# A hybrid decoder layer on 8 cores: the order of the input projection's tiles and of the mixers behind them is changed, and the first loads are cut differently

## The chip, the cores and the metric

The kernel runs on the 8 cores of one Trainium2 chip, one program for all of them. Each core computes 64 of the 512 prompt positions (and two positions ahead of them that the convolution needs) and one of the 8 decode sequences. Nothing is exchanged between cores. The metric is the device time in microseconds (us) of the slowest core, as the median over runs.

## The reference

One layer, all in f32. Sizes: model width 2048, 512 prompt positions, 8 decode sequences of one position, feed-forward width 5632.

```python
h = rmsnorm(x, norm1); z = h @ w_in          # 2048 -> 3848 columns, split among three mixers
# A: au, av (512 each): gelu, per-group norm of v, causal 128x128 position mixing, times u
# B: bq (16 heads x 64), bk, bv (2 x 64): q and k normed per head, window of 128, sinks, bias, softmax
# C: cq, ck (4 heads x 64), cv, co (4 x 128), gates: mLSTM with running maximum, per-head norm, sigmoid(co)
x = x + concat(A, B, C) @ w_out              # 2048 -> 2048
z = rmsnorm(x, norm2) @ w_up                 # 2048 -> 11264
x = x + (silu(g) * a) @ w_down               # g, a: the halves of z behind a width-3 causal convolution
```

The keys and values of a core's window and the mLSTM over the whole prompt need h at positions that other cores own, so each core computes tiles ck and cv for all 516 columns of its x, tiles bk, bv and av for 198 of them, and everything else for its own 70.

## The kernel before

**Weights.** All weights come as 178 units of 1 MB, 128x2048 f32, in one fixed order (`IN_UNITS`, then 16 of `w_out` from `U_OUT` = 30, then 132 of the feed-forward). SP issues their loads in that order into 13 places in SBUF: 5 from the start (`ring`), 4 more when the early half of h is dead (`ring_e`, `EARLY_DONE`), 3 when its later half is (`ring_h`, `SIDE_DONE`), 1 at the end of the input projection (`ring_o`). A load waits until the unit that had its place is used (`half_used` counts finished halves). The place list gives before: 5 places until unit 17 is done, 9 until unit 21 is done, 12 until unit 29 is done, then 13.

**The split.** TensorE multiplies in fp32r, and each f32 operand is cut in a rounded upper part and the rest. So ScalarE writes the upper part of every unit's two halves (`hi_half`, line 836) and VectorE the lower (`lo_half`, line 1123), six halves ahead at most (`SPLITS`). TensorE then does upper times both parts of h, and lower times the upper part of h. The units are of four kinds of cost on TensorE: wide tiles (ck, cv), narrow tiles over 198 columns (bk, bv, av), cq over 70, and row units (bq, au, co, and everything from unit 30 on) with tokens as the stationary operand and 512 weight columns moving.

**The order by hand.** Every engine has one instruction stream, and where a mixer's step stands in it is written in tables: `PE_STEPS[u]` runs behind unit u on TensorE, `PE_MID[u]` between its halves; `ACT_STEPS[u]` behind the split of unit u + 2 on ScalarE; `DVE_MID[u]` and `DVE_STEPS[u]` on VectorE ahead of and behind the reading of tile u, both behind the lower part of unit u + 2. ScalarE reaches step u only when unit u - 1 is done, for its split of unit u + 2 waits for that. Before, the input projection has the order ck, ck, bk, bq, bq, bv, bq, bq, cq, bq, bq, cq, bq, bq, four cv, four av, four au, four co. Attention runs in two halves of 8 heads (scores0, prob0, turn0, out0, and the same with 1) with the sample's heads between (s_scores, s_prob, s_turn, s_out); its scores and softmax lie under the wide cv tiles. The mLSTM (decay, keys, values, c_scores, c_outer, c_sums, c_state, c_sample) lies behind it, under av, au and co.

**The handover.** Unit 30, the first of `w_out`, multiplies the attention part of `mix`. It needs `mix_b` (the attention result complete), then its upper part from ScalarE (`upper_mixed`) and its lower part from VectorE (`split_mixed`). Before, these stand at u = 24 and u = 25.

**The head.** x comes in four pieces of 4 chunks of 128 rows; the constants (`first`, with the norm's weight g1, eps and the identity) come on ScalarE's queue. ScalarE scales, rounds and squares the chunks, VectorE makes the lower parts and sums the squares, and `first_tiles` does units 0 and 1 chunk by chunk as the pieces come.

Of the kernel before, what the change touches and what calls it, by code (L numbers as in the profile page):

```python
# [28 lines left out]
P = 128  # L29
# [29 lines left out]
IN_UNITS = [("ck", 0), ("ck", 1), ("bk", 0), ("bq", 0), ("bq", 1), ("bv", 0), ("bq", 2), ("bq", 3), ("cq", 0), ("bq", 4), ("bq", 5),  # L59
            ("cq", 1), ("bq", 6), ("bq", 7)] + [(kind, i) for kind in ("cv", "av", "au", "co") for i in range(4)]  # L60
U_BK, U_BV, U_CV, U_AV, U_AU, U_CO, U_OUT = 2, 5, 14, 18, 22, 26, 30
# [34 lines left out]
FIRST, FIRST_N = packed([("ident", P), ("inv_d", P), ("inv_128", P), ("inv_64", P), ("ones", P), ("g1", KC), ("eps", 1), ("gate_sum", GATE_N)])  # L96
# [7 lines left out]
def hybrid_layer(nc, io):  # L104
# [33 lines left out]
    first = sb.take("first", [P, FIRST_N])  # L138
    param = sb.take("param", [P, PARAM_N])
# [100 lines left out]
    mx, sm, es = (sb.take(n, [QN, 8, 2]) for n in ("mx", "sm", "es"))  # L240
# [18 lines left out]
    def const(name):  # L259
        return first[:, FIRST[name][0]:FIRST[name][1]]  # L260
# [27 lines left out]

    raw_places = [(t[:, i, :], low[:, i, :]) for t, low, n in ((ring, low_ring, RAW), (ring_e, low_e, RAW_E), (ring_h, low_h, RAW_H),
                                                              (ring_o, low_o, 1)) for i in range(n)]  # L290
    EARLY_DONE, SIDE_DONE, OWN_DONE = half_no(U_AV, 0), half_no(U_AU, 0), half_no(U_OUT, 0)
# [27 lines left out]
    def done(n):  # L319

        return half_no(n, 1) + 1

# [4 lines left out]
    def group_bank(g):  # L327

        return 1 + 2 * (g % 2)
# [23 lines left out]
    def bank(u):  # L353

        return 2 * (tile_no(u) % 2)
# [21 lines left out]
    def store(eng, dst, src):  # L377
# [11 lines left out]
    ACT_STEPS = {1: ["norm", "gates", "gates_log"], 4: ["gates_exp"], 6: ["bias", "k_square"], 8: ["k_root", "group0"],  # L389
                 9: ["q_square0"], 10: ["q_root0"], 12: ["scores0"], 13: ["group1"], 14: ["q_square1"], 15: ["q_root1"],  # L390
                 16: ["scores1", "turn0"], 17: ["s_scores", "turn1"], 20: ["values", "decays"], 22: ["v_gelu", "c_sums"],
                 24: ["c_state", "c_square"], 25: ["group2", "v_square"], 26: ["c_root"], 27: ["u_gelu"], 29: ["group3"]}
    DVE_EARLY = {5: ["gate_rows"]}
    DVE_MID = {14: ["group1"], 15: ["q_norm1"], 16: ["s_scores"], 17: ["out0", "s_prob"]}
    DVE_STEPS = {1: ["gates"], 4: ["g_scale"], 5: ["rows_out"], 8: ["kv_norm"], 9: ["group0"], 10: ["q_norm0"], 11: ["scores0"],
                 12: ["prob0"], 15: ["scores1"], 16: ["turn0", "prob1"], 17: ["turn1", "s_turn"], 18: ["out1", "s_out"],
                 19: ["decay"], 20: ["keys"], 21: ["c_scores"], 22: ["c_outer"], 23: ["c_sample"],
                 24: ["a_wm"], 26: ["v_scale"]}
# [33 lines left out]
    def _(sp):  # L432
# [7 lines left out]
        def load_x(q):  # L440
            sp.dma_start(x[:, 4 * q:4 * q + 4, :], io["x"][:, 4 * q:4 * q + 4, :]).then_inc(s(f"x_in{q}"), 16)
# [22 lines left out]
    def _(pe):  # L464
# [88 lines left out]
        def step(name):  # L553
            if name[:5] == "group":

                g = int(name[5])
                pe.wait_ge(s("in_tok"), g + 1)
                for i in range(4):
                    mm = pe.transpose(ps[:, group_bank(g), i * NT:(i + 1) * NT], group_tok(g)[:, i * P:(i + 1) * P],
                                      ident[0:NT, 0:NT])  # L560
                mm.then_inc(s("in_turned"), 1)
            if name == "norm":
                pe.wait_ge(s("sq_total"), 1)
                for i in range(2):
# [16 lines left out]
            if name == "rows_out":  # L581
# [1116 lines left out]
```

## Time and profile before

| | |
|---|---|
| runs before | 685.19, 687.4, 688.23 us; median 687.4 |
| the profiled execution | 689.74 us |
| its span, slowest core | 688.2 us (core 7); the cores lie between 681.5 and 688.2 |
| TensorE, VectorE, ScalarE busy in the span | 94%, 83%, 69% |
| moved by DMA | 196.12 MB, 285 GB/s over the span |
| first matmul, first matmul of unit 30 | 15.1 and 235.4 us |

The span is the time from the first to the last instruction of a core; the launch lies around it. A busy TensorE is not TensorE at its peak: its records are modelled ends of pipelined matmuls, and at half the clock the same work is busy twice as long. The clock column gives the mean clock that was granted, as a share of 2.4 GHz.

### The profile page before, as it was taken

What the parts mean: (1) busy time and instruction counts of PE and PEld (TensorE: products, weight loads), DVE (VectorE), ACT (ScalarE), POOL (GpSimd) and SP (SyncE); (2) the same over time, 40 slices, a digit from 0 to 9 for tenths busy, and PEclk for the clock granted to TensorE, in tenths of its full rate; (3) what the DMA queues carried; (4) which work ended last, traced back from release to release, by engine and by line L of the source; (5) the groups of instructions that cost most, each with busy time, mean ns of one, the idle gap of its engine ahead of it and who ended that gap; (6) DMA issues with size and microseconds to landing.
All of it is one profiled execution on the core that took longest, in us unless ns stands there. A gap on an engine that the chain in (4) does not pass through costs nothing.

```text
span 688.2 us, 10988 instructions; the slowest of 8 cores (681.5 to 688.2 us)
## 1 busy us (share of the span) xinstructions
PE 644.1 (94%) x3155; PEld 438.5 (64%) x3155; DVE 569.8 (83%) x823; ACT 476.3 (69%) x663; POOL 18.9 (3%) x54
## 2 busy tenths in 40 slices
PE   1988689999999899988999999999999999999996
PEld 1956567989996466645666666666666666666663
DVE  3887869865786798979888889888999999999987
ACT  4944254521545977788777777877888888888884
POOL 0000000000100000000000000000000000000010
PEclk9999579999999999988888888889999999999999
DMA  8954267321799999999999999999999999999991
GB/s 220 348 216 150 95 230 252 116 74 62 260 340 293 275 267 335 346 344 347 334 329 344 346 347 345 330 334 340 345 349 333 331 343 348 343 338 332 343 327 50
DMA packets 28535, 196.12 MB, mean 285 GB/s; under 512 B 3602, under 2 KB 4122, under 8 KB 5174
## 3 DMA queue, kind: packets, MB, share of 16 engines
q1 hardware_dynamic: 26580, 191.46, 82.9%
q10 hardware_dynamic: 1898, 3.96, 1.8%
q8 instruction: 28, 0.46, 0.3%
q14 instruction: 29, 0.24, 0.2%
HBM read 194.14 MB, written 1.27 MB: 284 GB/s over the span
## 4 chain that ended last, share of the span: by engine, by line
PE 77%; DVE 11%; issue 4%; ACT 4%; DMA 3%; DVEq 0%; SPq 0%; ACTq 0%
PE ps L533 41%; PE ps L537 21%; PE ps L509 4%; DVE low_ring L1123 3%; DMA x<-x 3%; PE ps L517 2%; PE ps L505 2%; ACT w_hi L836 2%; PE ps L515 1%; PE ps L798 1%; DVE low_ring_h L1123 1%; PE ps L671 1%; DVE conv L1458 1%; PE ps L626 1%; DVE rs L1215 0%
## 5 line engine op out<-in xcount | busy, mean ns | idle before, releaser
L1123 DVE TENSOR_TENSOR low_ring<-ring,w_hi 128x1024 fp32r<-128x1024 f32 x166 | 195.0, 1218 | 29.7 <-ACT w_hi L836 29.3
L836 ACT ACTIVATE w_hi<-ring 128x1024 fp32r<-128x1024 f32 x166 | 167.0, 1049 | 26.0 <-PE ps L517 16.2
L533 PE MATMUL ps<-w_hi,h_hi 128*70 128x512 f32 x352 | 144.1, 410 | 2.3 <-ACT w_hi L836 2.3
L533 PE MATMUL ps<-w_hi,h_lo 128*70 128x512 f32 x352 | 143.9, 409 | 0.0
L1123 DVE TENSOR_TENSOR low_ring_e<-ring_e,w_hi 128x1024 fp32r<-128x1024 f32 x96 | 112.5, 1218 | 17.6 <-ACT w_hi L836 17.6
L836 ACT ACTIVATE w_hi<-ring_e 128x1024 fp32r<-128x1024 f32 x96 | 95.7, 1048 | 6.3 <-PE ps L517 4.2
L1123 DVE TENSOR_TENSOR low_ring_h<-ring_h,w_hi 128x1024 fp32r<-128x1024 f32 x72 | 84.5, 1218 | 5.9 <-ACT w_hi L836 5.8
L533 PE MATMUL ps<-w_hi,gate_hi 128*70 128x512 f32 x176 | 72.6, 412 | 3.8 <-DVE gate_lo L1470 2.0
L533 PEld LDWEIGHTS ps<-w_hi,h_hi 128*70 128x70 f32 x352 | 51.9, 147 | 36.4 <-issue 3.3
L836 ACT ACTIVATE w_hi<-ring_h 128x1024 fp32r<-128x1024 f32 x72 | 72.1, 1047 | 2.1 <-PE ps L537 1.9
L533 PEld LDWEIGHTS ps<-w_hi,h_lo 128*70 128x70 f32 x352 | 51.8, 147 | 33.6 <-issue 0.4
L533 PE MATMUL ps<-w_hi,gate_lo 128*70 128x512 f32 x176 | 71.7, 407 | 0.0
L509 PE MATMUL ps<-h_side,w_hi 128*128 128x396 f32 (+1 forms) x192 | 46.2, 335 | 0.0
L537 PE MATMUL ps<-low_ring,h_hi 128*70 128x512 f32 x128 | 41.5, 407 | 0.3 <-DVE low_ring L1123 0.3
L537 PE MATMUL ps<-low_ring_e,h_hi 128*70 128x512 f32 x124 | 41.1, 415 | 0.2 <-DVE low_ring_e L1123 0.2
L1458 DVE SCALAR_TENSOR_TENSOR conv<-zp,param,conv 128x68 f32<-128x68 f32 x176 | 39.0, 283 | 2.7 <-DVE conv L1458 0.5
L1035 ACT ACTIVATE z_tok<-ps,small 70x512 f32<-70x512 f32 x22 | 15.1, 685 | 37.3 <-PE ps L537 37.3
L517 PE MATMUL ps<-h_side,low_ring 128*128 128x198 f32 (+1 forms) x192 | 33.8, 274 | 6.1 <-DVE low_ring L1123 6.0
L533 PEld LDWEIGHTS ps<-w_hi,gate_hi 128*70 128x70 f32 x176 | 25.8, 147 | 19.6 <-issue 4.7
L533 PEld LDWEIGHTS ps<-w_hi,gate_lo 128*70 128x70 f32 x176 | 25.9, 147 | 14.8
L517 PEld LDWEIGHTS ps<-h_side,low_ring 128*128 128x128 f32 x192 | 29.2, 197 | 6.7 <-issue 6.7
L509 PEld LDWEIGHTS ps<-h_side,w_hi 128*128 128x128 f32 x192 | 33.0, 190 | 0.7 <-issue 0.4
(305 smaller groups left out, 960.5 us busy)
## 6 DMA issues: line engine op xcount, KB each, us to landing
ring<-units SPq DMA_DIRECT2D x81, 1024.0 KB, 13.4
ring_e<-units SPq DMA_DIRECT2D x48, 1024.0 KB, 14.8
ring_h<-units SPq DMA_DIRECT2D x36, 1024.0 KB, 16.1
ring_o<-units SPq DMA_DIRECT2D x11, 1024.0 KB, 15.6
x<-x SPq DMA_DIRECT2D x4, 1032.0 KB, 17.5
ring<-units SPq DMA_DIRECT2D x4, 512.0 KB, 17.0
param<-param ACTq DMA_DIRECT2D x1, 1187.0 KB, 7.1
bias<-bias ACTq DMA_DIRECT2D x1, 800.2 KB
```

What stands on the lines that cost most here:

```text
L505: pe.matmul(ps[:, bank(u), 0:S0], w, h_early[:, k, part, :], start=(k == 0 and part == 0), stop=False, skip_group_check=True)
L509: pe.matmul(side_out(u)[:, 0:2 * (XW - a)], w, h_side[:, k, :, a - S0:NS], start=(k == 0), stop=False, skip_group_check=True)
L515: pe.matmul(ps[:, bank(u), 0:S0], w, h_early[:, k, 0, :], start=False, stop=(k == KC - 1), skip_group_check=True)
L517: mm = pe.matmul(side_out(u)[:, 0:XW - a], w, h_side[:, k, 0, a - S0:NS], start=False, stop=(k == KC - 1), skip_group_check=True)
L533: pe.matmul(to, tokens(k, part), upper[:, i * COLS:(i + 1) * COLS], start=(start and part == 0), stop=False, skip_group_check=True)
L537: mm = pe.matmul(to, tokens(k, 0), lower[:, i * COLS:(i + 1) * COLS], start=False, stop=stop, skip_group_check=True)
L626: pe.matmul(ps[:, 5, i * NT:(i + 1) * NT], v_tok[:, j, i, 0:P], decay[:, j, i, :], start=(j == 0), stop=(j == 3))
L671: pe.matmul(ps[0:QN, 4 + a, 0:2 * NK], bq[:, 4 * i + a, 0:QN], kz[:, :, 0:NK], start=True, stop=True)\
L836: nc.scalar.activation(split_at(n, half)[0], raw(n)[:, half * HALF:(half + 1) * HALF], ACT.Copy).then_inc(s("w_hi"), 1)
L1035: nc.scalar.activation(z_tok[:, g % 2, :], ps[0:NT, g % 2, :], ACT.Copy, scale=small[:, 6:7]).then_inc(s("z_tok"), 1)
L1123: tt(lower, raw(n)[:, half * HALF:(half + 1) * HALF], upper.bitcast(F32), SUB).then_inc(s("w_lo"), 1)
L1458: o = stt(out=c, in0=zp[:, g % 2, i, b, w:w + ND], scalar=taps[:, GJ * g + b, i, w:w + 1], in1=c, op0=MULT, op1=ADD)
```

## The change

The tiles of the input projection get the order ck, ck, cv, cv, cq, cv, cq, cv, four bq, bk, four bq, bv, four av, four au, four co. All steps of the mLSTM move ahead of attention, under the cv tiles and the first bq; attention moves back, under bq, bv, av, au and co; out1 and s_out stand behind units 25 and 26, and the upper and lower part of the attention result at u = 28 and u = 29. The early half of h is dead behind unit 7, so `EARLY_DONE` is 16 finished halves instead of 36. PSUM banks are given by table. In attention, the squares of q are taken in the token layout, where ScalarE copies the rows out, with a sum over 64 (`q_sum`) on VectorE and a root of 70x8 on ScalarE, in place of a square, a matmul, a root and a reciprocal of 128x280 per half; and the exponential takes the maximum as its bias and the sum as its accumulator, one instruction for each head and key group, in place of a subtraction and a sum of 66x1552 on VectorE. In the head, x comes in five pieces (2, 2, 4, 4, 4 chunks), g1 and eps alone in `scale`, and `first` behind them on SP; norm1's mean moves behind the first half of unit 2.

```diff
-IN_UNITS = [("ck", 0), ("ck", 1), ("bk", 0), ("bq", 0), ("bq", 1), ("bv", 0), ("bq", 2), ("bq", 3), ("cq", 0), ("bq", 4), ("bq", 5),
-            ("cq", 1), ("bq", 6), ("bq", 7)] + [(kind, i) for kind in ("cv", "av", "au", "co") for i in range(4)]
+IN_UNITS = [("ck", 0), ("ck", 1), ("cv", 0), ("cv", 1), ("cq", 0), ("cv", 2), ("cq", 1), ("cv", 3), ("bq", 0), ("bq", 1), ("bq", 2),
+            ("bq", 3), ("bk", 0), ("bq", 4), ("bq", 5), ("bq", 6), ("bq", 7), ("bv", 0)] + \
+           [(kind, i) for kind in ("av", "au", "co") for i in range(4)]
-    EARLY_DONE, SIDE_DONE, OWN_DONE = half_no(U_AV, 0), half_no(U_AU, 0), half_no(U_OUT, 0)
+    EARLY_DONE, SIDE_DONE, OWN_DONE = done(IN_UNITS.index(("cv", 3))), half_no(U_AU, 0), half_no(U_OUT, 0)
-    PE_STEPS = {1: ["norm", "gates"], 5: ["rows_out"], 7: ["kv_norm"], 8: ["group0"], 9: ["q_norm0"], 11: ["scores0"],
-                14: ["q_norm1"], 15: ["scores1"], 16: ["turn0"], 17: ["turn1", "s_turn"], 18: ["out1", "s_out"], 19: ["values"],
-                20: ["keys"], 21: ["c_scores"], 22: ["c_outer", "c_sums"], 23: ["c_state", "c_sample"], 25: ["v_turn"],
-                26: ["group2", "c_norm"]}
-    PE_MID = {14: ["group1"], 16: ["s_scores"], 17: ["out0"]}
+    PE_MID = {2: ["norm"], 5: ["rows_out"], 7: ["c_scores"]}
+    PE_STEPS = {2: ["gates"], 5: ["keys"], 6: ["values0"], 8: ["values1", "c_outer"], 9: ["c_sums"], 10: ["c_state"],
+                11: ["c_sample"], 13: ["k_norm", "c_norm"], 14: ["group0"], 15: ["scores0"], 18: ["turn0", "v_own"], 19: ["group1"],
+                20: ["out0"], 21: ["scores1"], 22: ["s_scores"], 24: ["turn1", "s_turn"], 25: ["out1"], 26: ["s_out"],
+                27: ["group2", "v_turn"]}
+    ACT_STEPS = {1: ["norm"], 2: ["gates", "gates_log"], 4: ["gates_exp"], 5: ["bias", "decays"], 7: ["values0"], 8: ["values1"],
+                 10: ["c_sums"], 11: ["c_state"], 12: ["group0"], 13: ["q_root0", "k_square", "c_square"], 14: ["k_root", "c_root"],
+                 16: ["scores0"], 17: ["group1"], 18: ["q_root1"], 19: ["turn0", "v_own"], 22: ["scores1"], 23: ["s_scores"],
+                 24: ["v_gelu"], 25: ["turn1"], 26: ["group2"], 28: ["v_square", "u_gelu"], 29: ["group3"]}
+    DVE_MID = {3: ["gate_rows"], 5: ["rows_out", "decay"], 7: ["c_scores"], 16: ["scores0"], 17: ["prob0"], 19: ["turn0"],
+               22: ["scores1"]}
+    DVE_STEPS = {2: ["gates"], 4: ["g_scale"], 5: ["keys"], 7: ["v_diag"], 8: ["c_outer"], 12: ["c_sample", "q_sum0"],
+                 13: ["q_scale0"], 14: ["k_norm", "group0"], 17: ["q_sum1"], 18: ["q_scale1"], 19: ["group1"],
+                 20: ["c_norm", "out0"], 23: ["prob1", "s_scores"], 24: ["s_prob"], 25: ["turn1", "s_turn"], 26: ["out1"],
+                 27: ["s_out", "a_wm"], 29: ["v_scale"]}
...
         load_x(0)
         load_half(0, 0)
+        load_x(1)
         load_half(1, 0)
-        load_x(1)
         load_x(2)
+        load_x(3)
         load_half(0, 1)
         load_half(1, 1)
-        load_x(3)
+        load_x(4)
+        sp.dma_start(first[:], io["first"]).then_inc(s("first_in"), 16)
...
             if name in ("scores0", "scores1"):
                 i = int(name[-1])
                 act.wait_ge(s("prob_arg"), i + 1)
-                nc.scalar.activation(sx[:, 4 * i:4 * i + 4, :, :], sx[:, 4 * i:4 * i + 4, :, :], ACT.Exp)
+                for a in range(4 * i, 4 * i + 4):
+                    for v in range(2):
+                        nc.scalar.activation(sx[:, a, v, :], sx[:, a, v, :], ACT.Exp, bias=neg[:, a, v:v + 1],
+                                             accum_out=sm[:, a, v:v + 1])
...
-            if u == U_AU + 2:
+            if u == U_AU + 6:
                 upper_mixed("mix_b", slice(4, 12))
...
-            if u == U_AU + 3:
+            if u == U_AU + 7:
                 split_mixed(1, slice(4, 12))
```

## Rows read from the trace of the kernel before

**Rows 1.** Cores: span and mean granted TensorE clock.
```profile
core 0: 682.0 us, clock 0.982
core 4: 686.5 us, clock 0.983
core 7: 688.2 us, clock 0.934
```

**Rows 2.** Stages of core 0: length, busy time, clock, DMA share, GB/s.
```profile
300.00:500.00 200.00, 197.22 (x890) 119.82 (x889) 187.91 (x262) 171.81 (x238) 9.19 (x24) 1.00 1.00 341
500.00:680.00 180.00, 164.57 (x726) 95.79 (x724) 154.70 (x217) 138.45 (x191) 14.13 (x20) 1.00 0.93 319
```

**Rows 3.** Waits of core 0 from 300 to 680: total, times, longest.
```profile
ACT w_hi L836 <- DMA ring<-units: 13.1, 19, 1.7
```

**Rows 4.** Stages of core 7, columns as in rows 2.
```profile
15.10:41.00 25.90, 25.89 (x160) 25.68 (x160) 21.68 (x34) 22.73 (x34) 0.00 (x0) 1.00 0.87 304
...
41.00:235.40 194.40, 176.98 (x1088) 144.20 (x1088) 144.69 (x233) 88.51 (x131) 3.83 (x6) 0.93 0.59 193
...
69.00:90.00 21.00, 14.69 (x55) 10.93 (x55) 15.94 (x31) 7.01 (x10) 0.00 (x0) 0.59 0.33 107
...
97.00:103.00 6.00, 5.81 (x19) 3.23 (x17) 4.59 (x9) 2.52 (x4) 0.00 (x0) 0.59 0.41 164
...
310.00:460.00 150.00, 147.79 (x586) 90.28 (x587) 125.77 (x176) 117.01 (x162) 3.14 (x16) 0.81 1.00 339
```

**Rows 5.** SP's loads on core 7: start, length, queue, tile, count.
```profile
173.24 3.48 SPq L438 DMA_DIRECT2D ring_e<-units  x4
...
236.12 0.33 SPq L438 DMA_DIRECT2D ring_o<-units  x1
```

**Rows 6.** Loads of a place: count, KB each, median us to landing.
```profile
ring_e<-units SPq DMA_DIRECT2D x48, 1024.0 KB, 14.8
```

**Rows 7.** TensorE on core 7 in order of time: start, length, line, shapes.
```profile
113.35 1.09 PE L533 MATMUL ps<-w_hi,h_side 128*70 128x512 f32 x4
...
114.74 1.10 PE L533 MATMUL ps<-w_hi,h_side 128*70 128x512 f32 x4
...
173.86 1.73 PE L509 MATMUL ps<-h_side,w_hi 128*128 128x396 f32 x8
...
178.65 0.62 PE L694 MATMUL ps<-p_t,vz 128*128 128x264 f32 x2
...
235.40 0.40 PE L533 MATMUL ps<-w_hi,mix_hi 128*70 128x512 f32 x1
```

**Rows 8.** VectorE, 84 to 250, by line and shape: busy us, mean ns.
```profile
L1123 DVE TENSOR_TENSOR low_ring<-ring,w_hi 128x1024 fp32r<-128x1024 f32 x39 | 46.0, 1217 | 8.4 <-ACT w_hi L836 8.1 <-DVE mix L1117 0.3
...
L1337 DVE SCALAR_TENSOR_TENSOR sx<-ps,bias 66x388 f32<-66x388 f32 x8 | 3.9, 550 | 0.0
...
L1208 DVE TENSOR_TENSOR sx<-sx,sm 66x1552 f32<-66x1552 f32 x2 | 3.5, 1772 | 0.2
...
L1177 DVE TENSOR_TENSOR sums<-sums,ps 128x198 f32<-128x198 f32 x8 | 2.9, 360 | 0.8
...
L1306 DVE RECIPROCAL den<-den 128x280 f32<-128x280 f32 x1 | 1.9, 1905 | 0.1
...
L1307 DVE TENSOR_TENSOR num<-num,den 128x280 f32<-128x280 f32 x1 | 0.5, 450 | 0.1
```

**Rows 9.** ScalarE, the same stretch and columns.
```profile
L836 ACT ACTIVATE w_hi<-ring 128x1024 fp32r<-128x1024 f32 x38 | 38.8, 1051 | 19.3 <-PE ps L517 16.2 <-PE ps L537 3.0
...
L958 ACT ACTIVATE sx<-sx 66x1552 f32<-66x1552 f32 x2 | 3.0, 1507 | 0.0
L958 ACT ACT_TABLE_LOAD x2 | 2.6, 1283 | 14.0 <-DVE sx L1201 14.0
...
L983 ACT ACTIVATE av_junk<-ps 128x128 f32<-128x128 f32 x4 | 1.1, 274 | 0.3
...
L983 ACT ACTIVATION_READ_ACCUMULATOR av_junk<-ps 128x1 f32 x4 | 0.8, 195 | 0.0
```

More of the change, by code:

```diff
@@ L353, in bank, with read_no @@
     def bank(u):
[L355 removed]
+        return TILE_BANK[IN_UNITS[u]]
+    def read_no(kind, i):
+        return tile_no(IN_UNITS.index((kind, i))) + 1
     def squares_at(q):
@@ L389, in hybrid_layer @@
[L389 to L398, printed above, removed]
+    PE_MID = {2: ["norm"], 5: ["rows_out"], 7: ["c_scores"]}
@@ L595, in step @@
+                    mm = pe.matmul(ps[:, 7, i * NT:(i + 1) * NT], sel[:, i, :], m_row[:], start=True, stop=True)
                 mm.then_inc(s("rows_mm"), 1)
-            if name == "values":
-                pe.wait_ge(s("tile_read"), tile_no(U_CV) + 4)
-                pe.wait_ge(s("b_read"), 3)
-                for i in range(4):
+            if name in ("values0", "values1"):
+                n = int(name[-1])
+                if n:
+                    pe.wait_ge(s("v_tok"), 2)
+                else:
+                    pe.wait_ge(s("kw_made"), 1)
+                pe.wait_ge(s("tile_read"), read_no("cv", 2 * n + 1))
+                for i in range(2):
@@ L848, in squares, with h_upper @@
             nc.scalar.activation(squares_at(q), x[:, 4 * q:4 * q + 4, :], ACT.Square).then_inc(s("sq_made"), 1)
-        for q in range(4):
-            act.wait_ge(s(f"x_in{q}"), 16)
-            for k in range(4 * q, 4 * q + 4):
+        def h_upper(piece):
+            act.wait_ge(s(f"x_in{piece}"), 16)
+            for k in range(*X_PIECES[piece]):
                 g1 = const("g1")[:, k:k + 1]
@@ L1133, in sum_squares, with h_lower @@
             link(tt(at[:, 0:2, :], at[:, 0:2, :], at[:, 2:4, :], ADD))
-        dve.wait_ge(s("first_in"), 16)
-        for q in range(4):
-            dve.wait_ge(s(f"x_in{q}"), 16)
-            for k in range(4 * q, 4 * q + 4):
+        def h_lower(piece):
+            dve.wait_ge(s(f"x_in{piece}"), 16)
+            for k in range(*X_PIECES[piece]):
                 dve.wait_ge(s("h_hi"), k + 1)
@@ L1208, in softmax_scale, with exp_arg, exp_scale @@
             tt(sc, sc, t.unsqueeze(len(t.shape)).broadcast_to(list(sc.shape)), MULT).then_inc(s(prob), 1)
+        def exp_arg(sc, sk, m, n, e):
+            link(nc.vector.tensor_reduce(out=m, in_=sc, axis=AX_X, op=MAX))
+            link(tt(m, m, sk, MAX))
+            tt(e, sk, m, SUB)
+            ts(n, m, -1.0, None, MULT).then_inc(s("prob_arg"), 1)
+        def exp_scale(sc, t, e):
+            link(tt(t, t, e, ADD))
+            link(nc.vector.reciprocal(t, t))
+            tt(sc, sc, t.unsqueeze(len(t.shape)).broadcast_to(list(sc.shape)), MULT).then_inc(s("prob"), 1)
         def step(name):
@@ L1591 @@
     for name, value in (("ident", np.eye(P, dtype=f32)), ("inv_d", f32(1 / D)), ("inv_128", f32(1 / P)),
-                        ("inv_64", pair / f32(64)), ("ones", f32(1)), ("g1", chunks(norm1)), ("eps", f32(EPS)),
-                        ("gate_sum", gate_sum.reshape(P, GATE_N))):
+                        ("inv_64", pair / f32(64)), ("ones", f32(1)), ("gate_sum", gate_sum.reshape(P, GATE_N))):
         first[:, FIRST[name][0]:FIRST[name][1]] = value
+    scale = np.zeros((P, SCALE_N), f32)
+    for name, value in (("g1", chunks(norm1)), ("eps", f32(EPS))):
+        scale[:, SCALE[name][0]:SCALE[name][1]] = value
     def by_tile(v):
```

277 lines of the change are left out of this document (155 added, 122 removed).

## The prediction

> **What bounds the kernel now.** I read the cores first, then stages of a core at full clock and of the slowest one, then SP's loads, then TensorE's order of time with its idle stretches, then VectorE and ScalarE by line.
>
> The cores end within 7 us of each other, though core 7 has a lower clock than the rest [rows 1]. Core 4, at a mean clock of 0.983, is only 1.7 us faster than core 7. So something other than TensorE holds the cores at full clock. On core 0 TensorE is busy for 197 of 200 us from 300 to 500, but for 165 of 180 from 500 to 680, with the DMA engines at 341 GB/s before [rows 2]; in that stretch ScalarE waits for loads of `ring` 19 times, 13.1 us in all [rows 3]. A unit is 1.05 MB, so 341 GB/s is 3.08 us per unit. TensorE does a row unit in 2.78 us: a half starts at 113.35 and the next at 114.74 [rows 7]. From unit 30 on TensorE is therefore faster than the stream of weights. It lives on units that landed ahead, and when these are used up, the stream sets the end. That is the bound of the cores at full clock.
>
> Core 7 is granted 0.81 of the clock from 310 to 460 [rows 4]. That costs TensorE 19% of 150 us, 28 us, and it ends at 688.2. Without this loss its TensorE would be through at 660, while cores 0 and 4 end at 682.0 and 686.5 [rows 1]. So TensorE at full clock has some 22 to 26 us to spare behind unit 30; with the cap it has none, and core 7 was 1.7 us behind the stream.
>
> In the input projection the stream is held back: four places of `ring_e` are first filled at 173.2 [rows 5], and TensorE sets the pace. From 41.0 to 235.4, where unit 30 starts [rows 7], it is busy 177.0 of 194.4 us [rows 4]. It idles 17.4 us, and at a clock of 0.59 it does 14.7 + 5.8 us of its busy time [rows 4], of which 41%, 8.4 us, is lost. The work itself is 177.0 - 8.4 = 168.6 us. Some 26 us could at best be saved.
>
> **The head.** Cutting x in five pieces lets ScalarE begin when 0.5 MB is there in place of 1 MB and the constants: the first matmul moves from 15.1 to about 9 or 10. But the sets of chunks behind it wait for x, which has the same bytes ahead of it as before. x and the first two units are 6.3 MB, 21 us at the stretch's 304 GB/s [rows 4]. With ScalarE's squares ahead of the fourth piece and VectorE's sums ahead of the last piece's lower parts, four us each that before stood elsewhere, I walk the last set to an end at 39.7, where it was 41.0. Gain 1.3; bounds 0 and 3. norm1's mean and its wait move behind half of unit 2, hidden.
>
> **The input projection, TensorE.** The order of units alone changes nothing of the 168.6 us; the two matmuls over squared q go, 0.7. Up to unit 12 I find nothing TensorE would wait for: four wide tiles, each over twice the 4.8 us of a narrow one (173.86 to 178.65, [rows 7]), give VectorE and ScalarE, which need 2.4 and 2.1 us for a unit's split [rows 8, 9], time for the gates, rows and decays that stall TensorE now. Unit 12 ends at 134, adding unit by unit. Behind it narrow and row units of 4.8 and 2.78 us lie over attention, and the rule is that ScalarE does a step only behind the split of two units later. These waits come out, each as what must happen less what TensorE has to do meanwhile:
> - k_norm, behind unit 13: VectorE reads tile 12 (three of 0.36 with gaps, 1.2 [rows 8]), does c_sample (a reciprocal 1.9, three of 0.45 and small ones, 3.8) and q_sum (a third of a 66x1552 pass, 0.6); ScalarE loads the table (1.28 [rows 9]), roots, squares k: 7.4 less 2.8 is 4.6. scores0 waits another 1.1 for k_norm and group0 on VectorE.
> - turn0, behind unit 18: scores0 on VectorE (four of 0.55, a maximum 1.8, small ones: 4.5), table load and eight exponentials. None of this kind is in the trace; the nearest is the square with an accumulator, 0.27 for 128 elements with a read of 0.19, overlapping [rows 9], so 0.35 for 194, 2.8 in all, against one of 1.51 now (bounds 1.5 and 4). Then the split of unit 19 (1.9 and 1.2) and prob0 (1.77 and small, 2.3 [rows 8]): 3.4 more than TensorE has.
> - s_scores, behind unit 22: VectorE is full from prob0 on: the lower parts of five units 11.5, five tile reads 6.0, prob0 2.3, q_sum and q_scale 1.6, turn0 0.9, group1 0.4, c_norm 2.9, out0 0.3, scores1 2.1. That is 28 us, 2.4 more than TensorE has.
> - turn1, behind unit 24: maximum 2.4, table and exponentials 4.3, splits of unit 25 3.1, prob1 2.3, the sample's first step 0.5, together 12.6, against two units and s_scores: 6.7 (with rounding of the walk). Then s_turn: the sample's exponential, the split of unit 26, its scaling: 5.3. out1: 0.6.
> - unit 30 waits for `mix_lo`. From the end of v_turn: eight squares with accumulator 3.6, table and root 1.7, table and gelu 1.6, `upper_mixed` 0.6, split of unit 31 1.9 and 1.2, v_scale 1.8, `split_mixed` 0.7, 13.1 in all; TensorE has two units, 5.6: 7.4. Before, this handover is done at u = 25, five units early.
> Sum 31.5. So unit 30 starts at 39.7 + 167.9 + 31.5 = 239, against 235.4. Waits of 6 us were followed by a stretch at 0.59 of the clock now, from 69 to 90 [rows 4]; two such could cost 0 to 5 more. I take 241: TensorE reaches unit 30 5 us later (bounds: 20 us earlier if VectorE and ScalarE keep up, 9 later). The subtraction and sum that leave VectorE (four passes of 1.77, 7 us) and the square root path are in the lists above.
>
> **The stream.** `EARLY_DONE` at unit 7 opens nine places at 109 in place of 173, so the stream leads by some 4 units at 200. But a load needs a free place: 12 places and 25 units done at 199 let it come to 37, and there it stops for the waits of turn1 and s_turn until about 215. At 230 all 13 places are open, 43 units issued, landed by 239. Before, unit 42 was issued at 236.1 [rows 5], the 43rd, and a load landed 14.8 us behind its issue [rows 6], at 251; but the stream behind it was full. At 250 I have 45 units landed against 43. From there both run at 3.08 us per unit. With TensorE later by the slow clock the lead is nothing. So the stream's end moves 0 to 6 us earlier; I take 2. TensorE at full clock, 5 us later with 22 to 26 to spare, doesn't show.
>
> **The sum.** The profiled execution was 689.7, its span 688.2; 1.5 us lie around it. The runs before have a median of 687.4, which is a span of 685.9, within those of the full-clock cores. 687.4 - 2 gives 685.4, within 0.5% (3.4 us, about what a measurement of this kernel can tell from no change).
>
> **Rivals.**
> 1. *The waits behind unit 12 don't come* (engines keep up). For: VectorE is busy only 145 of 194 us [rows 4]. Against: the lists above leave it no gap from prob0 to scores1. TensorE would be at unit 30 at 209 to 220, the stream at its ceiling never, ahead by the 4 or 5 units gained, 12 to 15 us: 673 to 676.
> 2. *A capped core shows the late TensorE* (slower). A core at 0.81 has nothing to spare: 688.2 + 1.5 + 5 is 694.7, up to 698 with the slow clock. It decides if a core is capped for 150 us in most runs, and unit 30 is over 3 us late. For: cores 6 and 7 were in the profile. Against: the runs before were as fast as cores at full clock. The Trainium skill (TensorE: Matmul & The Clock Gate, The HAM clock gate) says that a limiter takes a whole die to 13/16 once a third core does dense matmuls. By that rule all four cores would come to 695; core 4 at 0.983 disagrees.
> 3. *Nothing moves*: the ceiling of 43 units at 243 and 250 is all that counts, and the stream is where it was: 687.
>
> **How the numbers follow.** The stream as forecast, with rival 3: 0.50, of which 0.12 is over 3.4 us faster and 0.04 slower. Rival 1: 0.24. Rival 2: 0.26, of which a tenth is within 3.4. Faster 0.36, same 0.37, slower 0.27. The range reaches from rival 1 to rival 2: 675 to 696; the likeliest case's own is 681 to 689.
>
> **What would show it.** TensorE without idle time from 41 to 134; waits at k_norm, turn0, turn1, s_turn and at unit 30, the last two over 4 us; unit 30 at 238 to 244; `ring_e` first filled at about 109; a stop of the loads at about 207 to 215; on cores at full clock, ScalarE waiting for `ring` late in the feed-forward as before. The prediction is wrong if unit 30 starts before 225 or the loads have no stop after 200.

## The result and the profile after

| | before | after |
|---|---|---|
| median (lowest to highest) | 687.12 us (685.19 to 688.23) | 693.03 us (691.91 to 693.8) |
| ratio, 95% interval | | 1.0081 [1.0058, 1.0103] |
| unit 30 starts, slowest core | 235.4 us | 246.7 us |
| unit 30 starts, mean of the cores | 234.7 us | 243.5 us |
| landed by 300 us, mean of the cores | 69.86 MB | 69.08 MB |

The change made the kernel slower by 0.8%. The forecast was 685.4, 0.3% faster. All ratios, here and below, leave out slow executions, in which one die ran at a lower clock than the other and over 1% longer. (The first row has four runs of each kernel. MB landed is the sum of GB/s times length over the stretches 0:42, 42:200, 200:250 and 250:300 of all eight cores, here and below.)

No core is capped now. Span and mean clock of three cores, for [rows 1]:

```profile
core 0: 685.8 us, clock 0.973
core 4: 687.7 us, clock 0.973
core 6: 690.1 us, clock 0.968
```

Stages of core 0 for [rows 2] (the last three columns are clock, DMA share, GB/s), and its waits for `ring` for [rows 3]:

```profile
200.00:250.00 50.00, 29.79 (x137) 19.24 (x136) 27.97 (x42) 32.16 (x64) 0.00 (x0) 0.80 0.71 236
250.00:300.00 50.00, 50.00 (x242) 31.50 (x240) 44.10 (x52) 37.34 (x46) 0.00 (x0) 1.00 0.96 311
300.00:500.00 200.00, 194.93 (x871) 117.82 (x870) 185.02 (x262) 171.85 (x237) 10.44 (x24) 0.99 1.00 341
500.00:680.00 180.00, 173.01 (x765) 103.31 (x764) 160.93 (x224) 144.70 (x201) 11.04 (x20) 0.99 0.95 325
```
```profile
ACT w_hi L863 <- DMA ring<-units: 6.9, 9, 1.5
```

The same stretches of core 0 before, first and second row here, which were not among the rows ahead of the prediction:

```profile
200.00:250.00 50.00, 46.87 (x264) 31.50 (x263) 38.20 (x58) 34.33 (x58) 0.00 (x0) 1.00 1.00 294
250.00:300.00 50.00, 47.70 (x211) 28.65 (x210) 42.88 (x49) 37.27 (x46) 0.00 (x0) 0.97 0.99 322
```

From 200 to 250 TensorE is busy 30 us of 50, in place of 47, and the DMA engines stand still for 29% of it. The weights pay for that by 300: 0.8 MB less have landed, as the mean of the cores. At the stream's rate that is 2.3 us, which is what lies between the two profiled executions (689.74 and 691.91 us). The medians are 5.9 us apart, and no trace shows the other 3.6. From 300 to 500 the stream is at 341 GB/s in both kernels, and from 500 on TensorE has 7 us of idle left where it had 15.

TensorE of core 6, its waits behind unit 12 (in brackets the idle time and what ended it), for [rows 7]:

```profile
145.15 1.00 PE L681 MATMUL ps<-kv_rs,first 128*128 128x198 f32 x2 [5.21 <-ACT kv_rs L962]
...
172.59 0.35 PE L713 MATMUL ps<-first,sx 66*128 66x66 f32 x1 [3.09 <-DVE sx L1262]
...
198.98 0.59 PE L705 MATMUL ps<-param,bq 128*8 128x256 f32 x2 [0.89 <-DVE sx L1397]
...
212.46 0.34 PE L713 MATMUL ps<-first,sx 66*128 66x66 f32 x1 [7.19 <-DVE s L1410]
...
219.16 0.35 PE L730 MATMUL ps<-first,s 8*128 8x8 f32 x2 [4.71 <-DVE s L1250]
...
246.71 0.67 PE L551 MATMUL ps<-w_hi,mix_hi 128*70 128x512 f32 x1 [8.31 <-DVE mix_lo L1461]
```

Stages of core 6 for [rows 4]: the first set, then up to unit 30, then stretches that follow a wait:

```profile
9.86:41.60 31.74, 28.10 (x160) 26.22 (x161) 24.14 (x39) 25.47 (x39) 0.00 (x0) 1.00 0.95 311
...
41.60:246.70 205.10, 174.28 (x1085) 144.86 (x1085) 142.51 (x241) 96.07 (x163) 3.83 (x6) 0.92 0.60 203
145.10:152.00 6.90, 6.85 (x21) 4.43 (x22) 5.66 (x11) 3.87 (x7) 0.00 (x0) 0.56 0.93 350
172.50:182.00 9.50, 9.41 (x57) 9.41 (x58) 8.95 (x18) 6.13 (x14) 0.00 (x0) 0.68 0.13 50
```

SP's loads on core 6, for [rows 5] (`x4` is four loads between the first start and the last end):

```profile
111.88 3.38 SPq L453 DMA_DIRECT2D ring_e<-units  x4
...
198.18 26.21 SPq L453 DMA_DIRECT2D ring_e<-units  x4
224.48 0.42 SPq L477 DMA_DIRECT2D x_tok<-x_tok  x1
228.63 10.17 SPq L453 DMA_DIRECT2D ring<-units  x4
238.96 0.33 SPq L453 DMA_DIRECT2D ring_o<-units  x1
251.34 0.33 SPq L453 DMA_DIRECT2D ring<-units  x1
```

The last two of the four loads from 198.18 on, one by one, and for the kernel before, on core 7, the load behind the one into `ring_o`:

```profile
205.35 0.33 SPq L453 DMA_DIRECT2D ring_e<-units  x1
...
224.06 0.33 SPq L453 DMA_DIRECT2D ring_e<-units  x1
```
```profile
238.40 0.33 SPq L438 DMA_DIRECT2D ring<-units  x1
```

The waits came where the forecast put them: 29.4 us behind unit 12, forecast 31.5. `ring_e` is filled at 112. Then the loads stop twice: from 205 to 224, and from 239 to 251. The second stop ends with the load of unit 43, which takes the place that unit 30 gives up. It is issued at 251.34, and in the kernel before at 238.40. That is later by 12.9 us, though unit 30 starts only 11.3 us later: it begins at half the clock (see the clock under "Why the prediction was wrong"), and its place is free 4.6 us behind its start in place of 3.0.

### The profile page after: what moved, and what is told of

Its sections match the earlier page's. It is cut to its first block, busy times and chain, and to the rows that moved or that the text cites. A ratio compares the mean times of both kernels' runs of the same rounds, so it can differ in the third digit from the quotient of the medians.

```text
span 690.1 us, 11011 instructions; the slowest of 8 cores (684.4 to 690.1 us)
## 1 busy us (share of the span) xinstructions
PE 629.9 (91%) x3151; PEld 428.5 (62%) x3151; DVE 563.6 (82%) x823; ACT 481.7 (70%) x693; POOL 25.3 (4%) x54
## 3 DMA queue, kind: packets, MB, share of 16 engines
HBM read 194.14 MB, written 1.27 MB: 283 GB/s over the span
## 4 chain that ended last, share of the span: by engine, by line
PE 68%; DVE 10%; DMA 7%; ACT 5%; issue 4%; SPq 4%; DVEq 0%; POOL 0%; ACTq 0%; POOLq 0%
PE ps L551 36%; PE ps L555 18%; DMA ring<-units 5%; SPq L453 4%; PE ps L527 3%; DVE low_ring L1157 2%; DMA x<-x 2%; PE ps L535 2%; ACT w_hi L863 2%; PE ps L523 2%; ACT sx L991 1%; PE ps L533 1%; PE ps L825 1%; PE ps L700 1%; DVE sx L1397 1%
## 5 line engine op out<-in xcount | busy, mean ns | idle before, releaser
L1157 DVE TENSOR_TENSOR low_ring<-ring,w_hi 128x1024 fp32r<-128x1024 f32 x156 | 184.0, 1220 | 30.8 <-ACT w_hi L863 30.3
L863 ACT ACTIVATE w_hi<-ring 128x1024 fp32r<-128x1024 f32 x156 | 157.4, 1050 | 43.6 <-PE ps L535 19.1
L1157 DVE TENSOR_TENSOR low_ring_e<-ring_e,w_hi 128x1024 fp32r<-128x1024 f32 x106 | 124.3, 1220 | 20.9 <-ACT w_hi L863 20.9
L551 PE MATMUL ps<-w_hi,h_hi 128*70 128x512 f32 x352 | 139.1, 395 | 2.3 <-ACT w_hi L863 2.3
L551 PE MATMUL ps<-w_hi,h_lo 128*70 128x512 f32 x352 | 138.8, 394 | 0.0
L863 ACT ACTIVATE w_hi<-ring_e 128x1024 fp32r<-128x1024 f32 x106 | 106.5, 1052 | 18.9 <-PE ps L535 8.7
L1157 DVE TENSOR_TENSOR low_ring_h<-ring_h,w_hi 128x1024 fp32r<-128x1024 f32 x72 | 84.7, 1219 | 12.3 <-ACT w_hi L863 12.3
L551 PEld LDWEIGHTS ps<-w_hi,h_hi 128*70 128x70 f32 x352 | 49.2, 140 | 35.3 <-issue 3.7
L555 PE MATMUL ps<-low_ring_e,h_hi 128*70 128x512 f32 x116 | 36.9, 399 | 0.8 <-DVE low_ring_e L1157 0.7
L1139 POOL COPY zp<-param 128x8 f32<-128x8 f32 x22 | 15.7, 714 | 532.3 <-ACT zp L1078 532.3
L551 PE MATMUL ps<-w_hi,mix_hi 128*70 128x512 f32 x64 | 26.1, 408 | 8.3 <-DVE mix_lo L1461 8.3
```

The costliest lines, as they stand in the source:

```text
L551: pe.matmul(to, tokens(k, part), upper[:, i * COLS:(i + 1) * COLS], start=(start and part == 0), stop=False, skip_group_check=True)
L555: mm = pe.matmul(to, tokens(k, 0), lower[:, i * COLS:(i + 1) * COLS], start=False, stop=stop, skip_group_check=True)
L863: nc.scalar.activation(split_at(n, half)[0], raw(n)[:, half * HALF:(half + 1) * HALF], ACT.Copy).then_inc(s("w_hi"), 1)
L1139: nc.gpsimd.tensor_copy(z[:, :, :, QN:QN + 2], conv_state[:, GJ * g:GJ * g + GJ, :, :].rearrange("p b i w -> p i b w"))\
L1157: tt(lower, raw(n)[:, half * HALF:(half + 1) * HALF], upper.bitcast(F32), SUB).then_inc(s("w_lo"), 1)
```

## The experiments

All ratios are to the kernel before, run beside each kernel. The experiments ran in four sets on four chips: e3 and e4; e5 to e8; e9 to e12; e13 to e15. In these sets the kernel before had a median of 692.3 to 696.4 and not 687.1, and no trace of it was taken in them. e8, with a time like its own, has 335.6 GB/s from 300 to 500 as the mean of its cores, where the kernel before had 340.4 in the first comparison. That is 1.4% less, for a time 1.3% longer. So kernels are compared by ratio only, and a comparison across sets carries both intervals. Two more experiments, e1 and e2, were to load only a quarter of each feed-forward unit, so that TensorE's own pace would set the end; they gave no result, and TensorE's slack behind unit 30 was not measured by itself.

The table has the kernels in the order of MB landed. "Unit 43 issued" is on the slowest core:

| kernel | unit 43 issued | MB by 300 us | ratio, 95% interval |
|---|---|---|---|
| e10 before, unit 30 late by 22 us | 260.2 | 64.61 | 1.0176 [1.0127, 1.0225] |
| e4 after, places opened as before | 253.6 | 68.09 | 1.0046 [1.0029, 1.0063] |
| e5 after, unaltered | 252.4 | 68.13 | 1.0039 [1.0023, 1.0055] |
| e13 before, 11 us late, no state stores | 248.3 | 68.16 | 1.0032 [1.0014, 1.0050] |
| e7 before, 11 us late | 249.1 | 68.24 | 1.0016 [1.0001, 1.0031] |
| e15 after, no state stores | 252.8 | 68.31 | 1.0052 [1.0038, 1.0066] |
| e8 before, new head | 240.1 | 68.94 | 0.9998 [0.9981, 1.0015] |
| e11 before, 11 us late at unit 140 | 237.1 | 69.28 | 1.0008 [0.9978, 1.0039] |
| e3 after, handover earlier | 243.8 | 70.04 | 0.9965 [0.9946, 0.9984] |
| e6 after, handover and steps moved | 241.7 | 70.20 | 0.9951 [0.9929, 0.9973] |
| e12 before, no state stores | 238.4 | 71.07 | 0.9873 [0.9839, 0.9908] |
| e14 e9 with the stores at 204 us | 233.3 | 72.09 | 0.9914 [0.9892, 0.9935] |
| e9 after, attention tightened | 234.7 | 72.97 | 0.9817 [0.9779, 0.9854] |

From e5 to e9 it is 4.84 MB and 2.2% of 696 us, 15.5 us: 3.2 us per MB, or 312 GB/s, near the rate of the stream. So what has landed by 300 us nearly sets the end. The line drawn through e5 and e9 has nine of the other eleven kernels within 0.25%; e12 is 0.3% under it and e14 0.6% over it.

**e3: the handover of the attention result earlier.**

```diff
-            if u == U_AU + 6:
+            if u == U_AU + 5:
                 upper_mixed("mix_b", slice(4, 12))
-            if u == U_AU + 7:
+            if u == U_AU + 6:
                 split_mixed(1, slice(4, 12))
```

> The changed kernel with the upper part of the attention result right behind the split at u = 27 and its lower part at u = 28, so unit 30 no longer waits 8.3 us for mix_lo. Theory A1 (the stream stopped because unit 30 was late and no place came free; its end follows unit 30): unit 30 at 238 to 241, the stop of the loads before 251 shortened by as much, time 686 to 688. Theory A2 (the loss is in the waits of turn1 and s_turn and in the half clock, the last wait only takes up time that the stream needs anyway): 691 to 693.

The 8.3 us wait at unit 30 is gone. Unit 30 starts at 240.8, where e4 and e15, which keep the late handover, have 248.9 and 248.2. The time is 0.9965, so 0.7% under the unaltered change in e5 and 0.8% under e4, which ran beside it: 5.1 and 5.6 us for 7 to 8 us of unit 30. That is A1's gain (5 to 7 us), not A2's.

**e4: the changed kernel with `EARLY_DONE` at 36 halves again.**

```diff
-    EARLY_DONE, SIDE_DONE, OWN_DONE = done(IN_UNITS.index(("cv", 3))), half_no(U_AU, 0), half_no(U_OUT, 0)
+    EARLY_DONE, SIDE_DONE, OWN_DONE = half_no(U_AV, 0), half_no(U_AU, 0), half_no(U_OUT, 0)
```

> The changed kernel with EARLY_DONE back at 36 finished halves, so that ring_e's four places open behind unit 17 and not behind unit 7. If the early opening is worth what the places hold (the stream ahead by 4 units for good): 12 us slower, 705 us. If the stream fills all places before the stop anyway, whatever the early opening: within 2 us of the changed kernel, 691 to 695.

`ring_e` is filled at 168.3 in place of 112, and nothing follows: 1.0046 against 1.0039, 68.09 MB against 68.13. Four places 56 us earlier are worth nothing: from 205 on the loads of both kernels wait for TensorE to free a place.

**e5: the changed kernel once more**, as the yardstick.

> The changed kernel itself, unaltered, as the yardstick for the three that run beside it. Theory A (unit 30 starts 11 us late, and while TensorE waits no place in SBUF comes free, so the stream of weights stands still and the end follows) and theory B (unit 30's lateness is slack of TensorE, and the loss comes from somewhere else, the head or the many short waits): both expect 0.4 to 1.2% above the kernel before, unit 30 at 244 to 249, as the first comparison gave. If it comes out level with the kernel before, the first verdict was the chip's, not the kernel's.

1.0039. Slower again, but by half of what the first comparison gave, and the two intervals don't meet. The difference goes with the rate of the stream, from 300 to 500 339.4 GB/s as the mean of the cores in the first comparison and 335.0 here: a faster stream leaves a late TensorE less cover. That is an argument; no run varied the rate alone, and the chips differ too.

**e6: with e3, and six steps moved** so that TensorE comes to them later or their makers do them earlier (the entries of the tables that change, shortened).

```diff
-    PE  13: ["k_norm", "c_norm"], 14: ["group0"],           24: ["turn1", "s_turn"], 25: ["out1"]
+    PE  13: ["k_norm"],           14: ["group0", "c_norm"], 24: ["turn1"],           25: ["s_turn", "out1"]
-    ACT 13: ["q_root0", "k_square", "c_square"]             DVE 12: ["c_sample", "q_sum0"]
+    ACT 13: ["k_square", "q_root0", "c_square"]             DVE 12: ["q_sum0", "c_sample"]
```

> The changed kernel with the handover of the attention result two steps earlier, and with steps moved so that k_norm, turn1 and s_turn come later on TensorE than what they wait for. Theory A: unit 30 starts a further 4 to 8 us earlier than with the handover alone (240.8), so at 233 to 237, the loads' stop between 200 and 240 shrinks, and the time is 1 to 2% under the changed kernel and 0.3 to 1.2% under the kernel before. Theory B: no more than 0.3% under the version with the handover alone, so about 0.3% under the kernel before.

Unit 30 at 238.7, later than the 233 to 237 expected, and 0.9951. That is under the kernel before by as much as theory A had, but only 0.9% under the changed kernel, where A had 1 to 2%, and the interval holds theory B's 0.3% too, so it decides nothing. The wait at turn1 stayed at 7.2 us. The one of 5.2 us at `k_norm` is gone, but 3.2 us stand at group0 behind it, and at turn0 it is 4.8 in place of 3.1. The one at s_turn went from 4.7 to 0.2, and 3.4 us came at out1. So a good part of a wait that is removed came back at the next step.

**e7: unit 30 late by 11 us in the kernel before.**

```diff
         def split_unit(n, stop, tokens, pieces):
+            if n == 30:
+                pe.wait_ge(s("w_hi"), half_no(n, 0) + 1)
+                for _ in range(48):
+                    pe.matmul(pieces[0][0] if pieces[0][2] else ps[0:NT, 0, :], tokens(pieces[0][1], 0), split_at(n, 0)[0][:, 0:COLS],
+                              start=True, stop=True, skip_group_check=True)
```

> The kernel before with 48 matmuls of 512 columns added right ahead of unit 30 (about 10 to 11 us of TensorE; their result is overwritten, nothing else is changed). Unit 30 starts at 246 in place of 235. Theory A: places come free 11 us later, the stream stands still for part of it, 4 to 8 us slower, 0.6 to 1.2%. Theory B: TensorE at full clock has over 20 us to spare behind unit 30, so 0 to 1 us, under 0.2%.

```profile
234.99 11.26 PE L529 MATMUL ps<-w_hi,mix_hi 128*70 128x512 f32 x48
```

Unit 30 starts at 246.1, and the load of unit 43 is issued at 249.1. The cost is 0.16% or 1.1 us (interval 0.1 to 2.2): about what theory B had, and far from A's 0.6%. At this point the late TensorE seemed nearly free, and the changed kernel's loss had no cause.

**e8: the new head in the kernel before.** `scale` alone, x in five pieces, the squares behind the rounded rows, the old order of units.

> The kernel before with the new head alone: g1 and eps in a load of their own, x in five pieces, squares behind the rounded rows, old order of units and tables. Theory A: the head is neutral, the first set of tiles ends within 1 us of 41 and the time is within 0.2% of the kernel before. Theory B (the loss is in the head): the first tiles end at 41.6 or later, with the loads of the first units held up, and the time is 0.3% or more above the kernel before.

0.9998: the head is neutral for the time. Its first set of tiles ends between 36.7 and 39.7 us on the eight cores, in place of 39.9 to 41.9, so earlier than either theory had. Core 4 then waits 5.3 us for VectorE's sums of the squares, to 42.0, so the gain ends there. In the changed kernel that step stands behind half of unit 2; e8 shows its head but for this.

**e9: e6 with the second half of attention tightened.**

```diff
-    DVE 23: ["prob1", "s_scores"], 24: ["s_prob"], 25: ["turn1", "s_turn"]
+    DVE 22: ["s_scores", "prob1"], 23: ["s_prob"], 24: ["turn1"], 25: ["s_turn"]
-    ACT 22: ["scores1"], 23: ["s_scores"], 24: ["v_gelu"], 25: ["turn1"]
+    ACT 22: ["scores1", "s_scores"],       24: ["turn1"],  25: ["v_gelu"]
```

> The kernel of the earlier tables with the second half of attention tightened: s_scores and prob1 one step earlier on VectorE (before the lower part of unit 25), s_scores and turn1 one step earlier on ScalarE, v_gelu one later. turn1 waits 4 us in place of 7.2 and unit 30 starts 3 to 6 us earlier, at 233 to 236 (238.7 before this). Theory A (the end follows unit 30 as far as the loads stop for it): 0.6 to 1.1% under the kernel before. Theory B (unit 30 doesn't count once it is within some us of the kernel before's 235): the same as the version ahead of it, 0.5% under.

The fastest of all: 0.9817 [0.9779, 0.9854], 12.7 us under the kernel before, and more than theory A had. In e6 VectorE waited 6.2 us for ScalarE's upper part of unit 25, which stood behind the eight exponentials, and only then did `prob1`, whose input was there when the exponentials ended at 205.0. With `prob1` ahead of that lower part turn1 waits 3.7 us. Unit 30 starts at 231.7. SP's loads stop for less (core 5):

```profile
199.66 16.74 SPq L453 DMA_DIRECT2D ring_e<-units  x4
216.48 0.45 SPq L477 DMA_DIRECT2D x_tok<-x_tok  x1
222.08 10.17 SPq L453 DMA_DIRECT2D ring<-units  x4
232.40 0.33 SPq L453 DMA_DIRECT2D ring_o<-units  x1
234.69 0.33 SPq L453 DMA_DIRECT2D ring<-units  x1
```

But unit 30 is only 3.7 us earlier than in the kernel before (5.9 as the mean of the cores), for a gain of 12.7 us. So the new order holds a second gain, which the late unit 30 had hidden. e12 and e14 look for it.

**e10: e7 with 96 matmuls, 22 us.**

> The kernel before with 96 added matmuls right ahead of unit 30, about 22 us of TensorE; their result is overwritten. Unit 30 starts at 257. Theory C (loads land 14 to 18 us behind their issue, so what is already queued covers a stop of the issues of some 10 us and no more: the first 11 us of lateness cost 1.1 us, the next cost all): 9 to 13 us slower, 1.3 to 1.9%. Theory B (TensorE has 22 to 26 us of slack): 1 to 3 us slower, under 0.45%.

1.76%, 12.3 us, as theory C had it. In its profile cores 2 and 3 are at a clock of 0.94 and end at 711.1 and 710.9; the six others end at 703.7 at the latest, 8.6 us behind the latest of e7. So the second 11 us cost 8.6 to 11.2 us, which excludes 22 us of slack. DMA of core 4 in 10 us stretches from 240:

```profile
240.00:250.00 10.00, 10.00 (x45) 6.05 (x44) 4.36 (x7) 0.00 (x0) 0.00 (x0) 1.00 1.00 389
250.00:260.00 10.00, 10.00 (x44) 6.01 (x43) 0.00 (x0) 0.00 (x0) 0.00 (x0) 1.00 0.13 57
260.00:270.00 10.00, 10.00 (x60) 7.27 (x59) 5.44 (x12) 7.24 (x10) 0.00 (x0) 1.00 0.62 211
```

Loads aren't issued from 236.5 to 260.9; what is queued lasts until 251.

**e11: the 48 matmuls of e7 ahead of unit 140.**

> The kernel before with the 48 added matmuls (11 us) not at unit 30 but in the feed-forward, ahead of unit 140, where TensorE waits for the stream; their result is overwritten. Theory C: with 13 places ahead of it the stream needn't stop and TensorE uses up what has landed meanwhile: 0 to 1 us. Theory D (added TensorE work costs its time wherever it stands): about what the same work at unit 30 cost or more, 2 to 11 us.

1.0008 [0.9978, 1.0039]: no cost that shows, where the stream is what TensorE waits for.

**e12: the kernel before without the stores of the mLSTM's end state** (part of the outputs stays unwritten; y is computed as before).

```diff
-                store(act, io["c_end"], c_end[:])
-                store(act, io["c_new"], c_new[:])
-                store(act, io["n_new"], n_new[:])
```

> The kernel before with the three stores of the mLSTM's end state left out (c_end, c_new and n_new, 258 KB from 214 us on; nothing else is changed, y is as before). In the kernel before the DMA engines are 96% busy from 220 to 230 us but move only 164 GB/s, in the changed kernel, which stores these at 130 us, 233 GB/s at a share of 0.72. Theory S (the stores slow the weights queued with and behind them, 1.4 to 1.7 MB): the stretch goes to about 300 GB/s and the kernel is 2 to 5 us faster, 0.3 to 0.7%. Rival (something else in that stretch, as the load of x_tok): no change, the stretch stays under 200 GB/s.

1.27% faster, 8.8 us (interval 6.4 to 11.2), above what theory S had. 258 KB are stored; at 336 GB/s they would be 0.8 us. Core 4 of the kernel before from 220 to 230, its stage row and its weight queue (packets, MB, share of the 16 engines):

```profile
220.00:230.00 10.00, 8.61 (x43) 5.17 (x42) 5.92 (x7) 9.27 (x26) 0.00 (x0) 1.00 0.94 117
```
```profile
q1 hardware_dynamic: 149, 1.13, 92.1%
```

And the same without the stores:

```profile
220.00:230.00 10.00, 8.62 (x40) 4.97 (x39) 5.82 (x8) 9.27 (x26) 0.00 (x0) 1.00 1.01 316
```
```profile
q1 hardware_dynamic: 433, 3.15, 100.3%
```

TensorE, VectorE and ScalarE do the same. Sixteen DMA engines have 160 us of time in these 10 us, so one packet of the weights takes 0.92 * 160 / 149 = 0.99 us with the stores and 0.37 without. As the mean of the cores the stretch has 164 GB/s before and 300 without the stores. By 300 us 1.8 MB more have landed than in e11, which is 5.3 us at 336 GB/s; the interval of the time reaches down to 6.4, so some us of the gain are not accounted for.

**e13: e7 and e12 together.**

> The kernel before with both edits at once: the three stores of the mLSTM's end state left out (they are not written; alone -1.27%) and 48 added matmuls ahead of unit 30 (11 us; alone +0.16%). If the two are independent they add to -1.1%. Theory E (the slow queue behind the stores and the late unit 30 take the same microseconds: without the stores the queue is empty sooner, and the lateness costs nearly its 11 us): between -0.2 and +0.5%, which is about what the changed kernel has, where the stores are out of this stretch and unit 30 is 11 us late.

1.0032. Without the stores the 11 us of lateness cost 1.59% (1.0032 less 0.9873), 11 us: about one for one, though the two kernels are of different sets and their intervals allow 7 to 15. With the stores they cost 1.1. In weights landed by 300 us it is 2.9 MB (e12 to e13) against 1.0 (e11 to e7). The two do take the same time, as theory E had it. The median time from a load's issue to its landing on core 4 from 210 to 250 shows how. Before:

```profile
ring<-units SPq DMA_DIRECT2D x4, 1024.0 KB, 17.1
```

In e12, without the stores:

```profile
ring<-units SPq DMA_DIRECT2D x4, 1024.0 KB, 7.5
```

In the changed kernel:

```profile
ring<-units SPq DMA_DIRECT2D x5, 1024.0 KB, 6.8
```

For the loads into `ring` issued from 225 to 242 it is, over the eight cores, 12 to 17 us before, 7 to 10 without the stores, and 6 to 7 in the changed kernel. So behind the stores 5 to 10 us of loads more are queued up, and most of a stop of the issues of 11 us is covered by them. Without the stores the queue is nearly empty, and each us that TensorE is late is nearly a us without weights.

**e14: e9 with the three stores late again** (issued from 199 to 206 us, by core, as a step of its own on ScalarE, in place of 125 to 132).

> The fastest kernel so far (tightened tables, unit 30 at 232; -1.83%) with the three stores of the mLSTM's end state issued at 210 us, as before the change, in place of 130. Theory S (the stores slow the weights behind them by about 2 MB): 4 to 9 us slower than that kernel, so -0.5 to -1.2% against the kernel before; the DMA engines stay busy but move under 250 GB/s in the 10 us behind them. Rival (they cost only in the kernel before, where x_tok and the copies of that stretch coincide): still -1.8%.

0.9914 against 0.9817 for e9: 0.97%, 6.7 us for the place of 258 KB. The two are of different sets, and their intervals allow 2.6 to 10.8 us; the 0.9 MB less that e14 has landed by 300 us is 2.6 us of the stream. What is left of e9's gain, 6.0 us, goes with a unit 30 that starts 7.0 us earlier than in the kernel before (227.7 against 234.7, means of the cores). From 210 to 220 its cores move 210 GB/s at a full DMA share; core 4:

```profile
210.00:220.00 10.00, 9.32 (x50) 6.78 (x51) 8.66 (x13) 5.21 (x7) 0.00 (x0) 1.00 1.00 171
```

**e15: the changed kernel without these stores.**

> The changed kernel with the same three stores left out (not written). At 130 us the weight stream is held by places, not by the queue, so by theory S they cost nothing there: the same as the changed kernel, +0.2 to +0.6% against the kernel before. If the stores cost the same wherever they stand: 0.7 to 1.3% under the changed kernel, so -0.3 to -0.9%.

1.0052 against 1.0039: at 130 us the stores cost nothing in time. They slow the weights there too. Core 4 from 130 to 140, first in e5, with the stores, then in e15, without:

```profile
130.00:140.00 10.00, 10.00 (x74) 8.48 (x71) 4.34 (x6) 5.59 (x9) 0.00 (x0) 1.00 1.02 234
```
```profile
130.00:140.00 10.00, 10.00 (x69) 8.32 (x66) 4.41 (x5) 5.70 (x9) 0.00 (x0) 1.00 1.02 311
```

As the mean of the cores the stretch from 128 to 144 has 292 GB/s in the changed kernel and 275 in e5, and 313 in e15: 0.3 to 0.6 MB. But here the loads wait for places (in e5, core 4, five loads into `ring` take from 117 to 140 to be issued), and its ScalarE waits for a load 0.2 us in all from 120 to 205, so what is lost is made up.

**Together.** The change gives back the stores, 8.8 us (e12), and pays for the late unit 30, about 11 us (e13): 2 us, 0.3%, slower. e13 does just these two in the kernel before and has 1.0032; the changed kernel has 1.0039 in its own set and, without stores, 1.0052 beside e13. So the two account for the changed kernel's loss within 0.2%. They don't account for the 0.81% of the first comparison; what made it twice as large is open.

## Why the prediction was wrong

**What held.** The stream as the bound at full clock: 1.4% less rate went with 1.3% more time, and MB by 300 us goes with the time of thirteen kernels. The walk of the waits: `k_norm` and scores0 5.7 forecast, 5.2 measured; turn0 3.4 and 3.1; s_scores 2.4 and 0.9; turn1 6.7 and 7.2; s_turn 5.3 and 4.7; out1 0.6 and none; unit 30 7.4 and 8.3. `ring_e` filled at 112 (forecast 109). The stop of the loads at turn1 and s_turn came too, but from 205 to 224, 19 us, where the forecast had 207 to 215: the place that ends it is that of unit 25, which TensorE reads behind both waits, up to 224.

**Unit 30: 246.7, forecast 241, upper bound 244.4.** The first set ends at 41.6, not 39.7. TensorE is idle 205.1 - 174.3 = 30.8 us up to unit 30, 0.7 less than forecast, and its busy time is 6.4 us over the forecast 167.9, of which 2 were allowed for the clock (bound 5). 1.9 and 4.4 late, 0.7 less idle time: 5.6 of the 5.7. The busy time has two misses that partly cancel. At the lower of the two levels (1.2 GHz) TensorE loses 10.5 us, counted in stretches of 1 us, not 2; and its work is 163.8 us, 4.1 less than forecast. The granted clock is 1.00 until 144, late in the wait that ends at 145.15, and 0.50 from there to 151; again 0.50 from 172 to 178, from 210 to 222, and from 244 to 250, over the start of unit 30, and from 86 to 90 before unit 12. The same count gives 10.8 us for the kernel before, where the forecast read 8.4 from mean clocks, so 2.4 of its 168.6 us of work were slow clock. The first set, forecast 1.3 us earlier than before with bounds of 0 and 3, came 0.6 later on the slowest core, and 1.1 earlier as the mean of the cores (41.0 and 39.9).

**The step that failed: "The stream".** It had 45 units landed at 250 against 43, and "TensorE at full clock, 5 us later with 22 to 26 to spare, doesn't show". By 250 both kernels have landed 53.7 MB, by 300 the changed one is 0.8 MB, 2.3 us, behind. The slack was read in the wrong place. TensorE's idle time at the end of the feed-forward says how long TensorE could be late with its own work. But a load waits for a place, and the places are freed by TensorE: a stop there stops the loads, and the weights too unless enough are queued. What is queued at that moment is the cover, 12 to 17 us of landing time before and 6 to 7 after. e10 and e13 show it: without cover, 11 us cost about 11 us. The forecast's own ceiling said the same. With 13 places unit 43 can't be issued before unit 30 is done, 244 by the forecast's numbers, so 45 units can't have landed at 250. It used the ceiling for the stop at 207 and left out the one at unit 30, 239 to 251. e3, in which unit 43 is issued 9 to 10 us earlier than in e5 and e4, shows that this one costs.

**The term that was missing.** In the kernel before the stretch from 200 to 250 has a DMA share of 1.00 and 294 GB/s, where 300 to 500 has 341 at the same share. The forecast took this stretch as "full". Full queues with a low rate were the effect of the stores at 214 us, and the change moved these. The forecast put this term at nothing without a reason; e12 and e14 price it, 8.8 us (6.4 to 11.2) and 6.7 (2.6 to 10.8). It is a gain, so it hid part of the loss: without it the miss would have been larger.

**The rivals.** Rival 1 fell with the waits. Rival 2, a capped core that shows the late TensorE, had the time nearly right (694.7), by luck: no core of the changed kernel is capped. The loss is one of all cores, through the places. The Trainium skill (TensorE: Matmul & The Clock Gate, The HAM clock gate) has the limiter take a whole die once a third core of it runs dense matmuls. In the traces with a capped core it was two cores of a die, 6 and 7 in the kernel before (mean clock 0.944 and 0.934, cores 4 and 5 0.983 and 0.977), 2 and 3 in e10 (0.936 and 0.941). It is not what made the change slower. Rival 3 had the ceiling and missed that unit 30's lateness moves it.

## What to carry to other kernels

Where a ring of buffers feeds the bound, a consumer's delay costs what the transfers already queued don't cover: read the time from issue to landing at that moment, not the consumer's idle time at the end. Compare GB/s between stretches with the same DMA share; a full share at a lower rate is a cost of its own, and what was issued just ahead of it is the suspect. And try a new order's steps a little before it is judged: the same order was 0.4% slower as it came (0.8% in the first comparison) and 1.8% faster with a dozen entries of its tables moved.

## What the runs showed that was not expected

Stores of 258 KB slowed the weights behind them: 0.99 us a packet in place of 0.37 on core 4 from 220 to 230, 1.9 MB less as the mean of the cores from 210 to 240 (264 GB/s, 328 without). At 130 us they took 0.3 to 0.6 MB, at a queue as full (DMA share 1.00). Why so much less is open. A full DMA share says nothing of this: it was 0.94 and 1.01 on core 4 from 220 to 230, at 117 and 316 GB/s. And the rate of the weight stream differed by set and chip, 340.4 and 339.4 GB/s as the mean of the cores in the first comparison and 335.0 to 338.2 in the experiments; the kernel before took 687 us there and 692 to 696 here.
